# Forget-gate products of tiles 1 to 7 in one run, with a sixth key bank in the first block

**Trace summary.** One profiled execution on the slowest core, in us unless ns is written; L12 is line 12 of the kernel. 1 busy time (PEld: TensorE's weight loads), 2 busy tenths in 40 slices (PEclk: granted clock), 3 DMA queues, 4 the chain that ended last, 5 costly groups with the idle time before them and its releaser, 6 DMA issues.

```text
span 288.0 us, 3936 instructions; the slowest of 8 cores (285.8 to 288.0 us)
## 1 busy us (share of the span) xinstructions
PE 278.4 (97%) x1462; PEld 224.6 (78%) x1462; DVE 207.9 (72%) x255; ACT 193.9 (67%) x266; POOL 17.9 (6%) x40
## 2 busy tenths in 40 slices
PE   6899999999999999999999999999999999999993
PEld 6577678888888888888998757788888888887682
DVE  0679900799552108979864897899989999997896
ACT  2699301577610378996773878978798887879692
POOL 3000301000033000012000000000000000000002
PEclk9999999999999999999999999999999999999999
DMA  6899750022408999689899999999999999998001
GB/s 155 281 295 348 120 160 9 0 76 74 146 5 179 220 274 329 190 244 243 308 308 325 331 341 338 339 337 339 321 328 328 331 338 348 335 311 325 11 0 73
DMA packets 24034, 67.40 MB, mean 234 GB/s; under 512 B 2360, under 2 KB 7512, under 8 KB 24016
## 3 DMA queue, kind: packets, MB, share of 16 engines
q1 hardware_dynamic: 21616, 59.56, 63.3%
q0 software_dynamic: 2256, 7.34, 11.0%
q10 hardware_dynamic: 144, 0.26, 0.5%
HBM read 66.56 MB, written 0.56 MB: 233 GB/s over the span
## 4 chain that ended last, share of the span: by engine, by line
PE 85%; DVE 5%; ACT 4%; DMA 3%; issue 2%; SPq 0%; DVEq 0%; ACTq 0%
PE ps L453 23%; PE ps L455 22%; PE ps L454 22%; PE ps L660 4%; DMA raw_late<-x_t 3%; PE ps L651 2%; DVE w_split L1164 2%; PE ps L639 1%; PE ps L740 1%; PE ps L510 1%; PE ps L635 1%; PE ps L719 1%; ACT w_split L868 1%; PE ps L757 1%; PE ps L726 1%
## 5 line engine op out<-in xcount | busy, mean ns | idle before, releaser
L1164 DVE TENSOR_TENSOR w_split<-raw_late,w_split 128x1024 fp32r<-128x1024 f32 x41 | 49.2, 1222 | 5.2 <-ACT w_split L868 4.3
L1164 DVE TENSOR_TENSOR w_split<-raw,w_split 128x1024 fp32r<-128x1024 f32 x31 | 37.2, 1220 | 21.5 <-ACT w_split L868 21.3
L868 ACT ACTIVATE w_split<-raw_late 128x1024 fp32r<-128x1024 f32 x41 | 42.9, 1058 | 3.7 <-PE ps L455 3.0
L868 ACT ACTIVATE w_split<-raw 128x1024 fp32r<-128x1024 f32 x31 | 32.0, 1055 | 17.2 <-PE ps L455 17.1
L453 PE MATMUL ps<-w_split,h_t 128*128 128x512 f32 (+1 forms) x108 | 41.8, 387 | 0.0
L455 PE MATMUL ps<-w_split,h_t 128*128 128x512 f32 (+1 forms) x108 | 40.5, 375 | 0.0
L454 PE MATMUL ps<-w_split,h_t 128*128 128x512 f32 (+1 forms) x108 | 40.4, 374 | 0.0
L453 PE MATMUL ps<-w_split,xs 128*128 128x512 f32 x88 | 34.3, 390 | 0.0
L455 PE MATMUL ps<-w_split,xs 128*128 128x512 f32 x88 | 34.3, 389 | 0.0
L454 PE MATMUL ps<-w_split,xs 128*128 128x512 f32 x88 | 34.2, 389 | 0.0
L453 PE MATMUL ps<-xs,w_split 128*128 128x512 f32 x62 | 25.5, 411 | 1.0 <-DVE w_split L1141 0.6
(11 more groups left out here) (211 smaller groups left out, 488.7 us busy)
## 6 DMA issues: line engine op xcount, KB each, us to landing
raw_late<-weights SPq DMA_DIRECT2D x44, 512.0 KB, 18.1
raw<-weights SPq DMA_DIRECT2D x31, 512.0 KB, 15.0
raw_more<-weights SPq DMA_DIRECT2D x20, 512.0 KB, 16.7
bias<-c_scratch POOLq DMA_DIRECT2D x8, 512.0 KB, 12.9
raw_late<-x_t SPq DMA_DIRECT2D x7, 512.0 KB, 13.2
raw_x<-weights SPq DMA_DIRECT2D x5, 512.0 KB, 18.1
raw<-weights SPq DMA_DIRECT2D x7, 256.0 KB, 13.7
ws<-ws_t POOLq DMA_DIRECT2D x1, 512.0 KB, 5.6
```

The costliest lines, as they stand in the source:

```text
L868: ins = act.activation(as_slot(slot, w_split[SPLIT[n][0]][:, 0, :]), raw[slot], ACT.Copy)
L1164: ins = dve.tensor_tensor(as_slot(slot, w[:, 1, :]), raw[slot], as_slot(slot, w[:, 0, :].bitcast(fp32)), ALU.subtract)
```

**Timings so far.**

| | us |
|---|---|
| median of 3 runs | 296.15 (291.99 to 297.8) |
| the profiled execution | 289.78 |
| its span, slowest core (0) | 288.0 |
| spans of the 8 cores | 285.8 to 288.0 |
| TensorE busy in the span | 278.4 |
| VectorE busy | 207.9 |
| ScalarE busy | 193.9 |

**Computes.**

```python
hn = rmsnorm(h, mix_pre_norm[i])
z = hn @ w_in[i]
q, k, v, f_logit, g = jnp.split(z, [...], axis=-1)      # 512, 512, 512, 8, 1024 columns
log_f = jax.nn.log_sigmoid(f_logit + b_forget[i])       # 8 forget gates a token
c = jnp.cumsum(log_f, axis=1)                           # bias c[t] - c[s] on the attention scores
```

**Change tried.** Nothing is computed differently; the order of TensorE's instructions changes, and one wait is dropped for k = 0. The forget products of tiles 1 to 7 leave the places between the keys and stand in one run behind the keys of k = 7, with `sum_by_token` directly behind them. `forget(0)` stays where it was, between the keys of k = 0 and k = 1. Bank 5 of k = 0 moves into the first block, so the second pass covers k = 1 to 7. The two spreads stand behind k = 3 and k = 5 instead of 4 and 6. For k = 0 the wait for the second half of the first weight unit is gone.

```diff
             for k in range(KT):
                 if k == 0:
                     first_keys()
-                else:
-                    forget(k - 1)
-                if k == KT - 1:
-                    pe.wait_ge(split_made, AT["x", k] + 1)
-                    forget(k)
                 pe.wait_ge(split_made, AT["x", k] + 1)
-                pe.wait_ge(split_made, AT[("half", k) if k >= 2 else ("w", U_K)] + 1)
-                keys_of(k, w_split[k // 2], (1, 3, 4) if k == 0 else K_PASSES[0])
-
-            for k in range(KT):
+                if k > 0:
+                    pe.wait_ge(split_made, AT[("half", k) if k >= 2 else ("w", U_K)] + 1)
+                keys_of(k, w_split[k // 2], (1, 3, 4, 5) if k == 0 else K_PASSES[0])
+                if k == 0:
+                    forget(0)
+
+            for k in range(1, KT):
+                forget(k)
+            sum_by_token()
+
+            for k in range(1, KT):
                 keys_of(k, w_split[k // 2], K_PASSES[1])
-                if k == 1:
-                    sum_by_token()
-                if k == 4:
+                if k == 3:
                     spread_rstd(0)
-                if k == 6:
+                if k == 5:
                     spread_rstd(1)
```

**Forecast.** TensorE's work and waits were taken to bound the kernel. Gains of 1.68 + 0.69 + 0.21 = 2.58 us on core 0 and 1.83 on core 3 gave 2.2 for the slowest core: 293.9 us, range 287.2 to 297.1.

**Effect.** Change in run time: -0.97%.

The changed kernel takes 293.66 us against 295.85 (medians of 20 runs each). The ratio is 0.9903, with a 95% interval of 0.9876 to 0.993: 2.9 us less, within 2.1 and 3.7. Forecast were 293.9 and a gain of 2.2.

A forecast was written before the change was run, and what follows sets the result against it.

The forecast's parts named there:

- What bounds the kernel: Whole kernel: TensorE, busy 278.4 of 288.0 us, holds 85% of the chain; only its doing or waiting less wins time.
- nothing behind the third pass runs on a clock of its own: Third pass to end: 235.5 to 235.7 us on three cores, so time won early reaches the end.
- one of the signs that the forecast had named against itself: Third pass to end, in the changed profile: a tail longer than 235.6 us would make the prediction wrong.
- The forget sets: First block, core 0: 4.93 us of sets out, 3.25 in as one run; gain 1.68.
- Bank 5: Three matmuls of k = 0 leave the second pass for core 0's idle at the start; gain 0.69, elsewhere 0.
- The helpers: Start of the third pass: its wait for the copy gets covered by more matmuls in front; gain 0.16 to 0.26, taken 0.21.
- Core 3's wait for its weights: Keys of k = 2 on core 3 wait until 18.18 regardless, so one set's 0.75 is not won: 1.83 instead of 2.58.
- The run without effect: Rival at the forget run: seven sets still cost 0.75 each, 5.25 instead of 3.25; gain 0.2, 295.9 us; chance 0.06.
- The loads' pace in the first block: Rival: the slowest core waits for loads at two or three k; gain about 0.7, 295.4 us; chance 0.14.
- The clock's fall: Rival behind the 4.95 us of narrow work: keys start at a lower clock, 4.0 us more, 297.9 us; chance 0.06.
- the rule on the clock's default: Trainium skill rule, weighed for forget run and sums: half clock is default, activity releases it, so light stretches could lose it.
- the sum for core 0: Core 0's whole gain: 1.68 from forget sets, 0.69 from bank 5, 0.21 from the third pass's wait, together 2.58 us.

The follow-up runs named there:

- e1_run_only: The kernel before with only the seven forget sets in one run behind the keys of k = 7, all else at its old place; ratio 0.9961.

**Why the prediction was right or wrong.**

**What bounds the kernel** held on most cores: TensorE's own work and starts set the time, and the distance from the third pass to the end stayed at 235.4 to 235.8 on every core without the late load. It missed on core 2, and with it the step that nothing behind the third pass runs on a clock of its own. The bias row there landed by the pace of the loads and held TensorE up: 241.9, one of the signs that the forecast had named against itself.

**The forget sets** were the mis-sized term: 1.68 in the sum, 1.91 measured (`e1_run_only`). The mechanism was right and the size off, because I took the pace of 0.229 from the 13 steps right behind a border. The first nine steps behind one take 2.18 us (12.07 to 14.25), then each takes 0.2267. With 15 x 0.2267 = 3.40 in the period of 4.20, a single set costs 0.80, not 0.75: part of the border was in what I counted as the keys' own pace. Five borders at 0.38 make the 1.91. A joined set at 0.43 was right (0.431), as was the run's length (3.25 with its way in; 3.16 from its start to the sums, 0.09 ahead of it).

**Bank 5** was right in size: 0.69, measured 0.67. That it is free only where TensorE idles at the start is argued, not shown: the start of k = 1 moves more with the loads than by these three matmuls.

**The helpers**: 0.21 taken of 0.16 to 0.26, measured 0.15, just under the lower end. The wait is the one named.

**Core 3's wait for its weights** did not come again in any of the changed kernel's three profiles. So the deduction of one set for the slowest core was not needed, and 2.2 came out under the 2.73 of the stretch and the 2.9 of the ratio, inside its interval. The forecast places of the third pass missed too: 47.79 on core 0 and 47.99 on core 3, not 49.7 and 50.6, because k = 1 started at 12.07 and 12.28 instead of 13.84 and 13.52. Those starts spread as widely over the cores before (11.86 to 13.84), so I put this down to how the loads landed; no run shows it.

**The rivals.** The run without effect is refuted by two counts of borders. The loads' pace in the first block showed on no core: in the changed kernel's three profiles TensorE waits for nothing between the first matmul of k = 1 and the third pass. The clock's fall did not come at the narrow run, nor at one of twice the length; so the rule on the clock's default that was weighed there had no effect in this place. It came elsewhere, behind idles of 1.8 us and more.

**The numbers.** 293.66 lies 0.24 under the forecast and inside 287.2 to 297.1, and the change is within 2%. So close a hit is luck in part: the sum for core 0 was 0.15 short of the 2.73, the deduction for core 3 took 0.4 more off without need, and both medians lie among executions with a late core. The range took the scatter of the times as given. Part of that scatter was something to be found: the one profiled execution in the upper group has the late load, and the other eleven have one to four cores 5 to 9 us behind at the same lower clock (0.972 to 0.982). That they all had the same late load is likely, and not shown.

**What to carry to other kernels.**

Count the borders between matmul forms, not the matmuls: small products in quarters of the array, put between wide ones, cost 0.38 us for each visit on top of their own 0.43, so gather them. To put another small form next to them won nothing here. Take an engine's pace from the middle of a long run, not from the steps behind a border. Compare a stretch that starts and ends on the same instructions on all cores: it shows 0.1 us where the time shows 2.

**What the runs showed of the hardware.**

- Quarters of the array (32 stationary columns each) to the full array and back: 0.38 to 0.39 us a visit (five visits less, 1.91 us; three more, 1.17 us). The whole visit costs 0.80, one full-width fp32 matmul in the same place 0.48.
- Narrow matmuls back to back, 8.1 us of them with no idle, kept a granted clock of 1.00. Idle of 2.19 us followed by transposes and 64-column matmuls gave 0.50 from 152 to 161 us; idle of 0.58 followed by the same gave 1.00. Ahead of wide matmuls an idle of 1.79 gave 0.50 on one core, and idles of 1.61 to 2.08 kept 1.00 on four.
- The eighth bias row, 512 KB, took 10.7 to 16.7 us to land behind queued weights in the changed kernel's profiles, 14.2 to 17.1 when it was issued 3.8 us earlier, and 19.1 to 21.4 with 1.5 MB put ahead of it on its own queue.
- The same program took 290 us on one chip and 307 on another. On the second the changed kernel's granted clock was 0.81 from 20 to 36 us, where it was 1.00 in that kernel's other two profiles.
